# Two feed-forward inputs whose first four units leave PSUM before the scale is known

## The chip, the cores and the metric

The kernel runs on one core of a Trainium2 chip. The metric is the device time of one execution in microseconds (us), and the runs shown are medians of whole executions. A profiled execution has a time of its own and, inside it, a span from the first to the last instruction.

## The reference, cut to what matters

Each of two layers runs a token mixer and then a SwiGLU channel mixer, each wrapped in two RMS norms:

```
def rms_norm(x, g):
    y = x * lax.rsqrt(jnp.mean(x * x, axis=-1, keepdims=True) + EPS)
    return y * g

def swiglu(h, w_in, w_out):
    g, u = jnp.split(h @ w_in, 2, axis=-1)
    return (jax.nn.silu(g) * u) @ w_out

for li in range(2):
    ...                                   # token mixer m
    x = x + rms_norm(m, g[1])
    f = swiglu(rms_norm(x, g[2]), ffn_w_in[li], ffn_w_out[li])
    x = x + rms_norm(f, g[3])
```

The width is 1024, the feed-forward width 2816 (22 tiles of 128), and there are 576 tokens: 512 of the prompt and 64 of the samples. Everything is float32.

## The kernel before, in words

**Layout.** Activations stand transposed, with the features on the 128 partitions and the 576 tokens along the row. A weight tile of 1024 by 128 is one unit: eight steps `k` over the features. Each product is made of three matmuls on split operands, a high part and a low remainder of the weights (`whi`, `wlo`) and of the activations (`hh`, `hl`). A unit writes a pair of PSUM banks, one for each half of the tokens (288 columns each), so it takes 2 x 8 x 3 = 48 matmuls. Four pairs, 0 to 3, cover the eight banks.

**The scale.** The norm ahead of the feed-forward input has a gain per feature, which is folded into `hh` and `hl`, and a factor per token, one over the root mean square. That factor is applied after the matmul. It is found so: ScalarE squares `x`, VectorE adds the squares up in `acc`, TensorE sums `acc` over the partitions (`token_sums`, ten small matmuls in the trace), ScalarE takes the root (`std_of`), VectorE inverts it and puts it on the diagonal of a matrix (`diag_of`), TensorE multiplies ones by that diagonal (`spread`, ten matmuls), and ScalarE copies the result into `rb`, the factor repeated on every partition (`rb_of`, semaphore `rb_ready`).

**The feed-forward input (FI0 for layer 0, FI1 for layer 1).** It makes 44 tiles in three parts. `first_tiles` runs units `n` to `n+3` while the normed activations are still being made, one `k` at a time, in lockstep with VectorE (`low`, `normed`, `add_squares`). Its last three steps run unit by unit, and `token_sums` stands after the first of these four, `spread` after the third. Then come units `n+4` to `n+7` (`tile_unit`), plain ones too. The other 36 tiles are made as 18 pairs of a gate tile and an up tile by a scheme of seven products (`seven`), whose weights need sums (`pair_sums`, `pair_last_sum`) and whose activations need sums (`ssum`, then `shi` by ScalarE and `slo` by VectorE, `x_lo`). The pair loop runs its own split of weights one pair ahead (`pair_hi`, `pair_lo`).

**How a unit leaves PSUM.** `ffn_evict` on VectorE multiplies the pair of banks by `rb` and writes SBUF: gate tiles (c = 0, 1) into `ftile`, up tiles (c = 2, 3) into `tmp`. ScalarE applies SiLU to the gate tile (`silu`), and GpSimd multiplies the two (`plain` in `ffn_gate`).

**What sets the order.** Each engine runs its own program in the order in which it is written; semaphores are the only link. `split_hi` (ScalarE) makes the high part of a weight unit once it has landed and its slot is free, `split_lo` (VectorE) the low part; `lo_ready` tells both TensorE and the load queue. The loads of the first pair's weights (`pair_load(0)`) wait until `split_lo(n+5)` is done, those of the second until `split_lo(n+7)` is done. VectorE comes to the weight sums of the first pair only behind `split_lo(n+7)` and the eviction of unit `n+4`. At the other place with `first_tiles`, the recurrent input RI, nothing is changed.

## Time and profile before

| what | us |
|---|---|
| median of 3 runs (1556.48 to 1561.97) | 1561.72 |
| the profiled execution | 1562.96 |
| its span | 1561.4 |
| TensorE busy | 1513.6 |
| VectorE busy | 1073.9 |
| ScalarE busy | 696.4 |
| GpSimd busy | 339.3 |

The mean clock granted to TensorE is 0.982 of full. TensorE is busy almost throughout, so what matters is found in the few places where it waits or runs at the lower clock. FI0's first units, with the start of its pairs, lie between 518 and 605 us of the span, FI1's between 1126 and 1212 us.

### The profile page before, as it was taken

The page shows a single profiled execution, that of the slowest core. Times are in us where ns is not written, and L with a number is a line of the kernel's source. Part 1 is how long each engine was busy: PE and PEld are TensorE (multiplying, and loading weights), DVE is VectorE, ACT ScalarE, POOL GpSimd, SP SyncE. Part 2 cuts the span into 40 slices and gives each one's busy share as a digit, 9 for nine tenths or more (in the row PEclk, how much of TensorE's full clock was granted, in tenths as well). Part 3 has the DMA queues.
Part 4 walks back from the last instruction along what each step waited for, and adds up shares of the span by engine and source line. Part 5 has one row for each costly group of instructions (what it writes and reads, how often), then busy time and mean ns, then how long its engine had stood idle before and what let it go on. Part 6 is the DMA issues. An engine that isn't in the chain of part 4 may idle for free.

```text
span 1561.4 us, 28472 instructions
## 1 busy us (share of the span) xinstructions
PE 1513.6 (97%) x10818; PEld 1487.4 (95%) x10818; DVE 1073.9 (69%) x1477; ACT 696.4 (45%) x1098; POOL 339.3 (22%) x300
## 2 busy tenths in 40 slices
PE   7999999999999999999999999997999999999997
PEld 7999999999999899999999998997989999999996
DVE  6454666766343789999953548858579999975434
ACT  5344432224342564555552434383545555554433
POOL 0100033333000332222210014528033222220002
PEclk9999999999999999999999999998999999999998
DMA  6322233232223112323142241221302333323211
GB/s 234 103 80 68 76 107 93 80 97 85 81 84 93 42 55 82 108 81 107 54 149 68 82 122 41 69 65 58 94 15 81 100 89 99 89 95 108 93 31 65
DMA packets 170507, 133.48 MB, mean 85 GB/s; under 512 B 4888, under 2 KB 147504, under 8 KB 170292
## 3 DMA queue, kind: packets, MB, share of 16 engines
q1 hardware_dynamic: 168756, 128.30, 27.6%
q0 software_dynamic: 1664, 3.95, 0.9%
q8 instruction: 63, 1.03, 0.3%
q14 instruction: 24, 0.20, 0.0%
HBM read 128.92 MB, written 3.29 MB: 85 GB/s over the span
## 4 chain that ended last, share of the span: by engine, by line
PE 83%; DVE 8%; ACT 3%; POOL 3%; issue 2%; DMA 1%; SPq 0%; ACTq 0%; DVEq 0%; POOLq 0%
PE ps L536 57%; PE ps L825 25%; DVE acc L1319 1%; DVE hl L1350 1%; POOL wide L1951 1%; DVE slo L1698 1%; DVE yb L1563 1%; DVE wide L1563 1%; DMA stage<-in_ffn_w_in_dram 1%; DVE acc L1329 1%; ACT whi L937 1%; DVE wlo L1633 0%; ACT wide L1263 0%; POOL sout L1950 0%; DVE mixc L1616 0%
## 5 line engine op out<-in xcount | busy, mean ns | idle before, releaser
L536 PE MATMUL ps<-hh,whi 128*128 128x288 f32 x2112 | 554.9, 301 | 19.6 <-DVE hl L1350 6.7
L536 PE MATMUL ps<-hh,wlo 128*128 128x288 f32 x2112 | 546.2, 297 | 0.0
L536 PE MATMUL ps<-hl,whi 128*128 128x288 f32 x2112 | 545.4, 297 | 0.0
L536 PEld LDWEIGHTS ps<-hh,whi 128*128 128x128 f32 x2112 | 374.6, 191 | 27.9 <-issue 13.9
L536 PEld LDWEIGHTS ps<-hl,whi 128*128 128x128 f32 x2112 | 374.4, 191 | 0.5
L536 PEld LDWEIGHTS ps<-hh,wlo 128*128 128x128 f32 x2112 | 374.5, 191 | 0.0
L1302 DVE TENSOR_TENSOR wlo<-stage,whi 128x1024 fp32r<-128x1024 f32 (+2 forms) x168 | 196.4, 1175 | 252.6 <-ACT whi L937 252.2
L937 ACT ACTIVATE whi<-stage 128x1024 fp32r<-128x1024 f32 (+2 forms) x168 | 165.3, 994 | 391.6 <-PE ps L536 372.6
L825 PE MATMUL ps<-shi,whi 128*128 128x288 f32 x576 | 171.8, 298 | 5.7 <-ACT tmp L1175 5.7
L825 PE MATMUL ps<-slo,whi 128*128 128x288 f32 x576 | 172.1, 299 | 0.0
L825 PE MATMUL ps<-shi,wlo 128*128 128x288 f32 x576 | 171.9, 298 | 0.0
L1166 ACT ACTIVATE whi<-mixc 128x512 fp32r<-128x512 f32 x144 | 90.4, 629 | 84.3 <-PE ps L825 72.6
L825 PE MATMUL ps<-hh,whi 128*128 128x288 f32 x432 | 127.3, 295 | 0.0
L825 PE MATMUL ps<-hh,wlo 128*128 128x288 f32 x432 | 127.1, 294 | 0.0
L825 PE MATMUL ps<-hl,whi 128*128 128x288 f32 x432 | 127.0, 294 | 0.0
L1633 DVE TENSOR_TENSOR wlo<-stage,whi 128x512 fp32r<-128x512 f32 x108 | 116.0, 1075 | 4.0
L825 PEld LDWEIGHTS ps<-shi,whi 128*128 128x128 f32 x576 | 109.8, 191 | 6.1 <-issue 6.1
L825 PEld LDWEIGHTS ps<-shi,wlo 128*128 128x128 f32 x576 | 110.0, 191 | 0.0
L825 PEld LDWEIGHTS ps<-slo,whi 128*128 128x128 f32 x576 | 109.8, 191 | 0.0
L1917 POOL TENSOR_TENSOR tmp<-tmp,rb 128x576 f32<-128x576 f32 x36 | 51.5, 1431 | 226.8 <-DVE tmp L1673 226.8
L536 PE MATMUL ps<-wlo,hh 128*128 128x384 f32 (+1 forms) x320 | 100.1, 337 | 0.0
L1633 DVE TENSOR_TENSOR wlo<-mixc,whi 128x512 fp32r<-128x512 f32 x144 | 94.7, 676 | 0.0
(197 smaller groups left out, 2295.6 us busy)
## 6 DMA issues: line engine op xcount, KB each, us to landing
stage<-in_ffn_w_in_dram SPq DMA_DIRECT2D x88, 512.0 KB, 4.1
stage<-in_ffn_w_out_dram SPq DMA_DIRECT2D x40, 512.0 KB, 4.4
stage<-in_gm_w_in_dram SPq DMA_DIRECT2D x32, 384.0 KB, 3.9
stage<-in_gm_w_in_dram SPq DMA_DIRECT2D x24, 512.0 KB, 3.7
stage<-in_gm_w_out_dram SPq DMA_DIRECT2D x24, 512.0 KB, 3.8
stage<-in_rg_w_in_dram SPq DMA_DIRECT2D x16, 512.0 KB, 4.1
stage<-in_rg_w_out_dram SPq DMA_DIRECT2D x8, 512.0 KB, 3.8
wide<-in_x_prompt_dram SPq DMA_DIRECT2D x2, 1024.0 KB, 7.4
```

What stands on the lines that cost most here:

```text
L536: return pe.matmul(out, w, x, start=start, stop=stop)
L825: return pe.matmul(out, w, x, start=start, stop=stop, skip_group_check=True)
L937: act.activation(whi[:, s, 0:width], stage[:, s, 0:width], ACT.Copy).then_inc(hi_ready, 1)
L1166: act.activation(hslot(whi, o), src, ACT.Copy).then_inc(s_hi, 1)
L1302: dve.tensor_tensor(wlo[:, s, 0:width], stage[:, s, 0:width], whi[:, s, 0:width].bitcast(F32), ALU.subtract).then_inc(lo_ready, 1)
L1319: dve.tensor_tensor(acc[:, at], acc[:, at], tmp[:, r % 3, at], ALU.add).then_inc(sq_added, 1)
L1329: dve.tensor_tensor(acc[:, half(h)], acc[:, half(h)], tmp[:, r % 3, half(h)], ALU.add).then_inc(psq_added, 1)
L1350: dve.scalar_tensor_tensor(hl[:, k, at], xT[:, k, at], gain(layer, i, k), hh[:, k, at].bitcast(F32), ALU.mult, ALU.subtract).then_inc(h_lo, 1)
L1563: dve.scalar_tensor_tensor(y, y, gain(*POST_GAIN[p], k), rb[:, half(h)] if h or k else PBC(0), ALU.mult, ALU.mult)\
L1633: dve.tensor_tensor(hslot(wlo, o), src, hslot(whi, o).bitcast(F32), ALU.subtract).then_inc(s_lo, 1)
L1698: dve.tensor_tensor(slo(j), ssum(j), shi[:, j].bitcast(F32), ALU.subtract).then_inc(sx_lo, 1)
L1917: pool.tensor_tensor(u, u, rb[:, :], ALU.mult).then_inc(u_scaled, 1)
```

## The change

In both feed-forward inputs, and not in RI:

- TensorE runs the end of `first_tiles` without `token_sums` and `spread`. `token_sums` now stands in the middle of unit `n+4`, between the halves of its tokens, and `spread` behind that unit. The banks that they write change (`TOK`, `BC`), so they wait for those pairs to be copied out.
- ScalarE copies the four pairs of banks, unscaled, into SBUF as the units end, with `split_hi(n+5)` in between, and takes the root only after that.
- VectorE does `split_lo(n+4)` and `split_lo(n+5)` before `diag_of`. When `rb` is there it multiplies the four copies by it, from SBUF to SBUF; SiLU and GpSimd's first products wait for that (`raw_scaled`).
- Unit `n+6` waits for `rb`, because the banks that `spread` wrote are its own.

The core of the diff:

```
             def BC(j, c):
                 if j == 0:
                     return psf[:, 6 * BANK + c * P:6 * BANK + min((c + 1) * P, TT)]
-            return ps[:, c, HT:HT + P] if c < NC else ps[:, 0, HT + P:HT + P + TS]
+            at = 4 * (j % 2)
+            return ps[:, at + c, HT:HT + P] if c < NC else ps[:, at, HT + P:HT + P + TS]
...
-                    if m == 0:
+                    if m == 0 and name == "RI":
                         token_sums(j)
-                    if m == 2:
+                    if m == 2 and name == "RI":
                         spread(j)
...
             def ffn_in(name, layer):          # TensorE
                 first_tiles(name)
+                j = PRE[name]
+                def sums_of_tokens():
+                    pe.wait_ge(pair_free[3], free0[name][3] + 1)
+                    token_sums(j)
                 for c in range(4):
-                    tile_unit(base[name] + 4 * (PLAIN - 1) + c, c, PLAIN - 1 + free0[name][c], False)
+                    if c == 2:
+                        pe.wait_ge(rb_ready, j + 1)
+                    tile_unit(base[name] + 4 * (PLAIN - 1) + c, c, PLAIN - 1 + free0[name][c], False,
+                              between=sums_of_tokens if c == 0 else None)
+                    if c == 0:
+                        pe.wait_ge(pair_free[2], free0[name][2] + 1)
+                        spread(j)
...
-                std_of(j)                     # ScalarE, end of first_tiles
-                split_hi(n + 4)
+                if name == "RI":
+                    std_of(j)
+                    split_hi(n + 4)
+                else:
+                    split_hi(n + 4)
+                    for c in range(4):
+                        act.wait_ge(unit_done, n + c + 1)
+                        act.activation(halves(ftile(c if c < 2 else 8 + c)), pair(c), ACT.Copy).then_inc(pair_free[c], 1)
+                        if c == 1:
+                            split_hi(n + 5)
+                    std_of(j)
                 rb_of(j)
...
+                    if k == KD - 1 and name != "RI":      # VectorE, end of first_tiles
+                        split_lo(n + 4)
                     add_squares(j, k)
+                if name != "RI":
+                    split_lo(n + 5)
                 diag_of(j)
-                split_lo(n + 4)
+                if name == "RI":
+                    split_lo(n + 4)
                 dve.wait_ge(rb_ready, j + 1)
...
                 for c in range(4):            # VectorE, ffn_in
-                    if c == 3:
-                        split_lo(n + 5)
-                    ffn_evict(name, 0, c, g0, first=True)
+                    dve.wait_ge(pair_free[c], free0[name][c] + 1)
+                    w = ftile(c if c < 2 else 8 + c)
+                    dve.tensor_tensor(w if c < 2 else tmp[:, c - 2, :], w, rb[:, :], ALU.mult).then_inc(raw_scaled, 1)
                 split_lo(n + 6)
                 split_lo(n + 7)
                 ffn_evict(name, 1, 0, g0)
```

VectorE's program at the end of `first_tiles` and the start of `ffn_in` in FI0, before; `wlo<-stage,whi` is a `split_lo`, `ps` is PSUM, and the last row is the first of the first pair's weight sums:

```order
L1350 SCALAR_TENSOR_TENSOR hl<-xT,par,hh 128x288 [waits h_hi_ready]
L1319 TENSOR_TENSOR acc<-acc,tmp 128x288 [waits squares_ready,squares_added]
L1319 TENSOR_TENSOR acc<-acc,tmp 128x288 [waits squares_ready]
L1334 RECIPROCAL rtok<-std 128x5 [waits std_ready]
L1336 TENSOR_TENSOR tmp<-ident,rtok 128x640 [waits rtok_ready]
L1302 TENSOR_TENSOR wlo<-stage,whi 128x1024 [waits weights_hi_ready]
L1500 TENSOR_TENSOR ffg<-ps,rb 128x576 [waits unit_done,rb_ready]
L1500 TENSOR_TENSOR ffg<-ps,rb 128x576 [waits unit_done]
L1500 TENSOR_TENSOR tmp<-ps,rb 128x576 [waits unit_done]
L1302 TENSOR_TENSOR wlo<-stage,whi 128x1024 [waits weights_hi_ready] x2
L1500 TENSOR_TENSOR ffg<-ps,rb 128x576 [waits unit_done]
L1615 TENSOR_TENSOR mixc<-stage 128x512 [waits pair_weights_landed0]
```

The same stretch in the changed kernel:

```order
L1380 SCALAR_TENSOR_TENSOR hl<-xT,par,hh 128x288 [waits h_hi_ready]
L1332 TENSOR_TENSOR wlo<-stage,whi 128x1024 [waits weights_hi_ready]
L1349 TENSOR_TENSOR acc<-acc,tmp 128x288 [waits squares_ready,squares_added]
L1349 TENSOR_TENSOR acc<-acc,tmp 128x288 [waits squares_ready]
L1364 RECIPROCAL rtok<-std 128x5 [waits std_ready]
L1366 TENSOR_TENSOR tmp<-ident,rtok 128x640 [waits rtok_ready]
L1719 TENSOR_TENSOR ffg<-ffg,rb 128x576 [waits pair_free0,rb_ready]
L1719 TENSOR_TENSOR ffg<-ffg,rb 128x576 [waits pair_free1]
L1719 TENSOR_TENSOR tmp<-ffg,rb 128x576 [waits pair_free2]
L1332 TENSOR_TENSOR wlo<-stage,whi 128x1024 [waits weights_hi_ready] x2
L1530 TENSOR_TENSOR ffg<-ps,rb 128x576 [waits unit_done]
L1649 TENSOR_TENSOR mixc<-stage 128x512 [waits pair_weights_landed0]
```

Two low parts of weights moved ahead of the root's inverse, and the four multiplications behind the wait for `rb` read SBUF twice instead of PSUM and SBUF; everything from `split_lo(n+6)` on keeps its place behind them.

ScalarE's program in the same stretch, before; `whi<-stage` is a `split_hi`, the table load belongs to the first SiLU:

```order
L976 ACTIVATE tmp<-xT 128x288
L947 ACTIVATE std<-ps,epsc 128x5 [waits tok_done]
L937 ACTIVATE whi<-stage 128x1024 [waits unit_done,weights_landed0]
L954 ACTIVATE rb<-ps 128x512 [waits bc_done]
L955 ACTIVATE rb<-ps 128x64
L1154 ACT_TABLE_LOAD
```

And in the changed kernel:

```order
L994 ACTIVATE tmp<-xT 128x288
L955 ACTIVATE whi<-stage 128x1024 [waits unit_done,weights_landed0]
L1172 ACTIVATE ffg<-ps 128x576 [waits unit_done] x2
L955 ACTIVATE whi<-stage 128x1024 [waits unit_done,weights_landed1]
L1172 ACTIVATE ffg<-ps 128x576 [waits unit_done] x2
L965 ACTIVATE std<-ps,epsc 128x5 [waits tok_done]
L972 ACTIVATE rb<-ps 128x512 [waits bc_done]
L973 ACTIVATE rb<-ps 128x64
L1184 ACT_TABLE_LOAD
L1184 ACTIVATE ffg<-ffg 128x576 [waits first_tiles_scaled] x2
```

The root now stands behind four copies and two high parts, and the SiLU of a tile waits for its multiplication.

## Rows read from the trace of the kernel before

**Rows 1.** The page's first part: busy time, share of the span, instructions

```profile
PE 1513.6 (97%) x10818; PEld 1487.4 (95%) x10818; DVE 1073.9 (69%) x1477; ACT 696.4 (45%) x1098; POOL 339.3 (22%) x300
```

**Rows 2.** The chain that ended last, FI0: start, length, what

```profile
564.71 5.31 DMA stage<-in_ffn_w_in_dram
...
592.36 1.82 DVE mixc L1615
595.28 196.02 PE ps L825 x1464
```

**Rows 3.** TensorE's timeline: start, length, tiles, count, idle before and its releaser

```profile
552.27 1.17 PE L536 MATMUL ps<-ones,acc 128*128 128x1 f32 x10
...
557.31 1.41 PE L536 MATMUL ps<-tmp,ones 128*128 128x128 f32 x10
...
560.41 0.37 PE L536 MATMUL ps<-hh,whi 128*128 128x288 f32 x1 [0.28 <-DVE ffg L1500]
...
566.85 0.29 PE L536 MATMUL ps<-hh,whi 128*128 128x288 f32 x1
...
595.28 0.58 PE L825 MATMUL ps<-shi,whi 128*128 128x288 f32 x1 [2.84 <-ACT tmp L1175]
...
1203.13 0.58 PE L825 MATMUL ps<-shi,whi 128*128 128x288 f32 x1 [2.88 <-ACT tmp L1175]
```

**Rows 4.** Stretches: length, TensorE busy (matmuls), granted clock, DMA share, GB/s

```profile
80.00:88.00 8.00, 8.00 (x52) 1.00 0.01 2
...
552.00:560.00 8.00, 8.00 (x50) 0.79 0.00 0
...
592.00:600.00 8.00, 5.16 (x30) 0.79 0.48 131
...
1200.00:1208.00 8.00, 5.12 (x22) 0.64 0.48 131
```

**Rows 5.** ScalarE's timeline in FI0

```profile
559.25 0.22 ACT L955 ACTIVATE rb<-ps 128x64 f32<-128x64 f32 x1
...
561.95 2.94 ACT L937 ACTIVATE whi<-stage 128x1024 fp32r<-128x1024 f32 x3
564.79 5.43 ACT L1194 ACTIVATE yb<-xT,par 128x576 f32<-128x576 f32 x8
```

**Rows 6.** VectorE's timeline in FI0, and one row of FI1

```profile
559.50 1.42 DVE L1500 TENSOR_TENSOR ffg<-ps,rb 128x576 f32<-128x576 f32 x2 [3.54 <-ACT rb L955]
...
564.84 3.59 DVE L1302 TENSOR_TENSOR wlo<-stage,whi 128x1024 fp32r<-128x1024 f32 x2
...
570.04 0.69 DVE L1615 TENSOR_TENSOR mixc<-stage 128x512 f32<-128x512 f32 x1 [0.95 <-DMA stage<-in_ffn_w_in_dram]
570.65 3.16 DVE L1616 TENSOR_TENSOR mixc<-stage 128x512 f32<-128x512 f32 x1
...
577.72 0.75 DVE L1500 TENSOR_TENSOR ffg<-ps,rb 128x576 f32<-128x576 f32 x1
...
1177.82 0.69 DVE L1615 TENSOR_TENSOR mixc<-stage 128x512 f32<-128x512 f32 x1 [0.90 <-DMA stage<-in_ffn_w_in_dram]
```

**Rows 7.** GpSimd's timeline in FI0

```profile
561.73 1.43 POOL L1904 TENSOR_TENSOR ffg<-ffg,tmp 128x576 f32<-128x576 f32 x1 [12.16 <-DVE tmp L1500]
565.06 2.29 POOL L1904 TENSOR_TENSOR ffg<-ffg,tmp 128x576 f32<-128x576 f32 x1 [1.89 <-DVE tmp L1500]
570.30 2.97 POOL L1908 TENSOR_TENSOR wide<-yb 128x1152 f32<-128x1152 f32 x1 [2.95 <-ACT yb L1194]
577.88 2.69 POOL L1910 TENSOR_TENSOR mixc<-yb,wide 128x1152 f32<-128x1152 f32 x1 [4.61 <-DVE wide L1694]
```

**Rows 8.** Groups by line and shape: busy, mean ns of one, idle before

```profile
L1360 DVE TENSOR_TENSOR hl<-ffg,hh 128x576 fp32r<-128x576 f32 x8 | 6.0, 752 | 0.4 <-ACT hh L1008 0.4
...
L1250 ACT ACTIVATE yb<-ps,hba 128x576 f32<-128x576 f32 x8 | 5.7, 737 | 1.1 <-PE ps L536 0.9
```

More of the change, by code:

```diff
@@ L163, in TOK @@
         def TOK(j):
-            return ps[:, 0, BANK - NT:BANK] if j else ps[:, 7, HT:HT + NT]
+            if j == 0:
+                return ps[:, 7, HT:HT + NT]
+            return ps[:, 7 if j % 2 else 0, BANK - NT:BANK]
         def BC(j, c):
@@ L315, in trunk_kernel @@
         u_scaled = sem("u_scaled")
+        raw_scaled = sem("first_tiles_scaled")
         ffn_gated = sem("ffn_gated")
@@ L553, in one_half, with by_half @@
                 return mm(o, lo_w, hh[:, k, half(h)], False, last)
-            def by_half(m, s):
+            def by_half(m, s, between=None):
                 for h in range(2):
+                    if h and between:
+                        between()
                     for k in range(KD):
@@ L805, in first_tiles, with tile_unit @@
                     last.then_inc(unit_done, 1)
-                    if m == 0:
+                    if m == 0 and name == "RI":
                         token_sums(j)
-                    if m == 2:
+                    if m == 2 and name == "RI":
                         spread(j)
-            def tile_unit(n, m, freed, last_unit, i=0, per=0):
+            def tile_unit(n, m, freed, last_unit, i=0, per=0, between=None):
                 pe.wait_ge(lo_ready, i * per + (n + 1))
@@ L814, in tile_unit @@
                 if not last_unit:
-                    last = by_half(m, slot(n))
+                    last = by_half(m, slot(n), between)
                 for k in range(KD if last_unit else 0):
@@ L953, in rb_of @@
                 else:
-                    act.activation(rb[:, 0:T].rearrange("p (c n) -> p c n", c=NC), ps[:, 0:NC, HT:HT + P], ACT.Copy)
+                    act.activation(rb[:, 0:T].rearrange("p (c n) -> p c n", c=NC), ps[:, 4 * (j % 2):4 * (j % 2) + NC, HT:HT + P], ACT.Copy)
                 act.activation(rb[:, T:TT], BC(j, NC), ACT.Copy).then_inc(rb_ready, 1)
@@ L1146, in first_tiles @@
                     square(j, k)
-                std_of(j)
-                split_hi(n + 4)
+                if name == "RI":
[9 more added lines that the diff above has]
+                    std_of(j)
                 rb_of(j)
             def silu(name, i, c):
-                act.wait_ge(pair_free[c], i + (free0[name][c] + 1))
+                if i == 0:
+                    act.wait_ge(raw_scaled, 4 * (PRE[name] // 2) + c + 1)
+                else:
+                    act.wait_ge(pair_free[c], i + (free0[name][c] + 1))
                 w = ftile(i * 2 + c)
@@ L1190, in ffn_in @@
                 silu(name, 0, 1)
-                for c in (5, 6, 7):
+                for c in (6, 7):
                     split_hi(n + c)
@@ L1590, in first_tiles, with ffn_evict @@
                     low(name, 1, k)
+                    if k == KD - 1 and name != "RI":
+                        split_lo(n + 4)
                     add_squares(j, k)
+                if name != "RI":
+                    split_lo(n + 5)
                 diag_of(j)
-                split_lo(n + 4)
+                if name == "RI":
+                    split_lo(n + 4)
                 dve.wait_ge(rb_ready, j + 1)
-            def ffn_evict(name, i, c, gated0, first=False):
+            def ffn_evict(name, i, c, gated0):
                 n = base[name] + c
@@ L1601, in ffn_evict @@
                 else:
-                    if not first:
-                        dve.wait_ge(ffn_gated, i * 2 + (gated0 + c - 3))
+                    dve.wait_ge(ffn_gated, i * 2 + (gated0 + c - 3))
                     times_rb(tmp[:, c - 2, :], c).then_inc(pair_free[c], 1)
@@ L1901, in plain @@
                         pool.wait_ge(f_act, KF * layer + 2 * i + c + 1)
-                        pool.wait_ge(pair_free[2 + c], i + free0[name][2 + c] + 1)
+                        if i == 0:
+                            pool.wait_ge(raw_scaled, 4 * layer + 3 + c)
+                        else:
+                            pool.wait_ge(pair_free[2 + c], i + free0[name][2 + c] + 1)
                         w = ftile(i * 2 + c)
```

## The prediction

> **What bounds the kernel now.** I read the busy shares first, then the chain of waits, then the timelines of the engines where the chain leaves TensorE. TensorE is busy 97% of the span [rows 1], so an edit can only win where TensorE waits or runs slowly, and can only lose by making it wait longer. The chain leaves TensorE in each feed-forward input (FI0, FI1) and comes back to it at the first pair: the load of the pair's weights, VectorE's sums of the second pair's weights, and TensorE going on at 595.28 us [rows 2]. The reader should see two losses there.
>
> The first is at the join of `first_tiles` and unit `n+4`. `token_sums` starts at 552.27, `spread` at 557.31, and unit `n+4` waits 0.28 us for VectorE's eviction before it starts at 560.41 [rows 3]. In this stretch the granted clock averages 0.79 over 8 us [rows 4]: with levels 1.2 and 2.4 GHz that is 0.42 x 8 = 3.4 us at the lower one, so 1.7 us are lost.
>
> The second is the stall of 2.84 us ahead of 595.28, and of 2.88 us ahead of 1203.13 in FI1 [rows 3]. It is put down to ScalarE's copy of the third product. That copy stands on ScalarE behind a high part which needs the first weight sum of the second pair, the VectorE work at 592.36 to 594.18 [rows 2]. So what ends last is VectorE's program from 570.04 on, where it starts the first pair's weight sums. From there to 594.18 it works without a break that a view shows. It started at 570.04 because the load came then, 0.95 us after it was free [rows 6].
>
> FI1 repeats FI0: its weight sums start at 1177.82 and its pairs go on at 1203.13 [rows 3, 6], 607.8 and 607.85 us later. I work FI0 out and count it twice.
>
> **The change, part by part.** *When `rb` is ready.* Before: 559.25 + 0.22 = 559.47 [rows 5], 0.75 us after `spread` ended (557.31 + 1.41 = 558.72) [rows 3]. After: from 552.27, where the first unit of `first_tiles` is done as before, TensorE has 27 matmuls of the other three units and 48 of unit `n+4` ahead of the end of `spread`. A unit of 48 takes 566.85 - 560.41 = 6.44 us [rows 3], 0.134 each, so 75 take 10.06. With `token_sums` 1.17, `spread` 1.41 and the same 0.75, `rb` is there at 565.66, which is 6.2 us later. This takes the clock as full throughout.
>
> *ScalarE's four copies.* A PSUM read of 576 columns costs 0.74 us [rows 8], so four copies and two high parts of 0.98 (2.94 for three [rows 5]) take 4.9 us between 552.4 and about 558, while TensorE is in units `n+1` to `n+4`. They cost nothing; without that cover they would delay the root by up to 3 us.
>
> *VectorE's four multiplications.* From SBUF such an operation takes 0.752 us [rows 8]; from PSUM two took 1.42 [rows 6]. So the source itself gains nothing.
>
> *The two low parts moved ahead of `rb`.* `split_lo(n+5)` is done near 557 instead of 564.2, so the first pair's load, 5.3 us in the chain [rows 2], lands near 562.5. VectorE's wait of 0.95 us for it goes. But VectorE takes the weight sums only in its order, so what counts is when it gets there.
>
> *From `rb` to the weight sums.* Before, 570.04 - 559.47 = 10.57 us. After, count from `rb` = 0. The multiplications end near 0.8, 1.45, 2.1 and 2.8. ScalarE's table load and two SiLUs lie alongside; its first high part started at 561.95 - 559.47 = 2.48 [rows 5], so `n+6` is ready at 3.5 and `n+7` at 4.5. GpSimd's first product needs the third multiplication; alone it takes 1.43 [rows 7].
>
> Now VectorE and GpSimd meet. A weight sum of 0.69 us by the row ahead of it took 3.16 and ended at 573.81 [rows 6], just after GpSimd's 570.30 + 2.97 = 573.27 [rows 7]; two low parts took 3.59 around a GpSimd product [rows 6, 7], which is 1.43 more than 2 x 1.08. In the same trace an eviction from PSUM at 577.72 took its plain 0.75 [rows 6] although a GpSimd operation started at 577.88 [rows 7]. So the engines take turns where VectorE reads SBUF twice, not where it reads PSUM. The Trainium skill, "SBUF — State Buffer", section "SBUF: two separate sides", says it as an exclusive lock between VectorE with two SBUF inputs and GpSimd, in which the loser is blocked for the whole instruction; by that rule the moved multiplications, once PSUM reads, now join the queue, and the trace agrees (3.16 against 0.69).
>
> Taking turns: product 0 from 2.8 to 4.2, `split_lo(n+6)` to 5.3, product 1 to 6.75, `split_lo(n+7)` to 7.85, the eviction of unit `n+4` 0.66 more (568.43 to 569.09, where the idle of 0.95 starts [rows 6]): the sums start at 8.5. Never colliding: `split_lo(n+7)` from 4.5 to 5.6, and 6.3 with the eviction. I take 8.5, since both rows of collisions show it.
>
> *Sum.* 6.2 + 8.5 - 10.57 = 4.1 us later per input (1.9 without collisions). What follows is VectorE work in the same order, with one long GpSimd operation across it as before: the gained activations are ready 9.8 us after `rb` (4.4 + 5.43 [rows 5]), against 10.75, so GpSimd meets the last weight sum rather than the second, for the same 2.5 us. The whole row moves by 4.1, and TensorE goes on at 599.4 instead of 595.28. TensorE itself would reach its first pair at 552.27 + 10.06 + 1.17 + 1.41 + 3 x 6.44 = 584.2, 2.0 us earlier than 560.41 + 4 x 6.44 = 586.2; that gain, made of the clock's 1.7 and the wait of 0.28, is spent waiting.
>
> Twice 4.1 is 8.2 on the profiled execution's 1562.96 us (span 1561.4 and 1.6 around it): 1571.2. That execution lay 1.2 above the median of 1561.72, so I forecast 1570 for a median. After each stall the clock comes back late: the stretches of 0.79 and 0.64 [rows 4] hold 3.4 and 5.8 us at the lower level, about 1.4 and at least 2.4 us lost once idle time is taken off. I leave that equal, with 1.5 us either way.
>
> **The rivals.**
> - *No collisions.* GpSimd's products fall into VectorE's idle gaps: 1.9 per input, 3.8 in all, 1565.5. For it: VectorE does idle from 2.8 to 3.5. Against it: the product is longer than that gap.
> - *The clock still falls* at the end of `first_tiles`, now ahead of `rb`: 1.7 more per input, 11.6 in all, 1573. For it: the waits of TensorE just ahead of 552 remain. Against it: the small `token_sums` directly behind them are gone, and where sums and `spread` stand in dense work, as at 80 to 88 us, the clock stays at 1.00 [rows 4].
> - *Faster: TensorE's own work sets the end.* Then 2.0 per input is won, and with the stall and the slow clock behind it gone too, 2 x (2.0 + 2.86) + 1.4 + 2.4 = 13.5: between 1558 and 1548. It decides if VectorE starts the weight sums at or ahead of 570.04, that is if `rb` comes no more than 10.57 - 8.5 = 2.1 us later than before. For it: the load is there 7.5 us earlier. Against it: 48 matmuls stand ahead of `spread` that did not.
> - *A new wait ahead of unit `n+6`*, on `rb` and on `split_lo(n+6)`: that is done at 565.66 + 5.3 = 571.0, and TensorE comes at 564.91 + 6.44 = 571.35. A miss of a few tenths would vanish in the later stall.
>
> **How the numbers follow.** A difference of about 0.5%, 7.8 us, is what a measurement of this kernel can tell from none; the bound is 1569.5, close to my forecast. Chances: the forecast 0.5 (1567 to 1572.5), no collisions 0.2, the clock still falling 0.15, faster 0.1, anything else 0.05. The forecast splits about 0.3 slower to 0.2 same; with the clock case and the rest slower is 0.5; same is 0.2 + 0.2 = 0.4; faster 0.1. The range leaves out the faster case and the far end of the clock case: 1562 to 1575.
>
> **What would show it.** Right: `rb` 13.4 us after the end of the first unit in `first_tiles` instead of 7.2; no wait for the first pair's load; the first weight sum near 574 in FI0; the multiplications or low parts stretched to over 1.2 us beside GpSimd; TensorE's waits in the first pair adding up to some 8 to 9 us instead of 2.84; full clock from 552 to 584. Wrong: weight sums that start at 570 or earlier, or a pair that goes on at or ahead of 595.

## The result, and the profile after

The changed kernel takes 1568.79 us (median of 5 runs, 1567.15 to 1569.23) against 1559.82 for the kernel before (5 runs, 1556.48 to 1561.97). The ratio is 1.0058 with a 95% interval of 1.0044 to 1.0073: slower by 9.0 us or 0.58%, just over the 0.5% of the prediction; no change at all lies outside the interval. The profiled execution took 1568.8 us, its span is 1567.3.

The page's first part of the changed kernel answers to [rows 1].

```profile
PE 1511.8 (96%) x10818; PEld 1484.4 (95%) x10818; DVE 1074.4 (69%) x1477; ACT 700.0 (45%) x1106; POOL 337.9 (22%) x300
```

TensorE does the same 10818 matmuls in 1.8 us less busy time, in a span that is 5.9 us longer. So the time went into waits, and the chain says which ones. The chain of waits of the changed kernel in FI0 (start, length, what):

```profile
552.43 13.02 PE ps L540 x98
...
569.74 4.01 DVE wlo L1332 x2
...
576.26 3.05 DVE mixc L1659
...
596.52 1.81 DVE mixc L1649
...
599.43 196.59 PE ps L831 x1464
```

In [rows 2] the chain left TensorE for a load of weights. Here it stays on TensorE for 98 matmuls, up to the end of `spread`, and then mostly on VectorE, with short pieces on ScalarE, up to the first weight sum of the second pair. The load is gone from it. TensorE's timeline of the changed kernel (start, length, tiles, count, idle before and its releaser) shows where that is paid:

```profile
551.34 0.40 PE L540 MATMUL ps<-hh,whi 128*128 128x288 f32 x1 [1.04 <-DVE hl L1380]
...
559.71 1.17 PE L540 MATMUL ps<-ones,acc 128*128 128x1 f32 x10
...
564.03 1.41 PE L540 MATMUL ps<-tmp,ones 128*128 128x128 f32 x10
...
586.61 0.40 PE L831 MATMUL ps<-hh,whi 128*128 128x288 f32 x1 [1.88 <-DVE wlo L1667]
...
590.39 0.37 PE L831 MATMUL ps<-shi,whi 128*128 128x288 f32 x1 [0.34 <-DVE slo L1732]
...
599.43 0.58 PE L831 MATMUL ps<-shi,whi 128*128 128x288 f32 x1 [5.63 <-ACT tmp L1205]
...
1162.38 0.40 PE L540 MATMUL ps<-hh,whi 128*128 128x288 f32 x1 [1.05 <-DVE hl L1380]
...
1210.48 0.58 PE L831 MATMUL ps<-shi,whi 128*128 128x288 f32 x1 [5.63 <-ACT tmp L1205]
```

The wait of 0.28 us ahead of unit `n+4` [rows 3] is gone. TensorE is at its first pair at 586.61 - 1.88 = 584.73 us and now waits 1.88 + 0.34 + 5.63 = 7.85 us there, where it waited 2.84.

The two executions are not in step: TensorE's last long wait for VectorE's `hl` in `first_tiles` ended at 550.67 before and at 551.34 after, for reasons ahead of the change. The two rows of before, in FI0 and FI1:

```profile
550.67 0.40 PE L536 MATMUL ps<-hh,whi 128*128 128x288 f32 x1 [1.04 <-DVE hl L1350]
...
1158.49 0.40 PE L536 MATMUL ps<-hh,whi 128*128 128x288 f32 x1 [1.03 <-DVE hl L1350]
```

So I measure each input from the end of that wait to the start of the matmul behind the last stall in the first pair. Before it is 595.28 - 550.67 = 44.61 us in FI0 and 44.64 in FI1. After it is 599.43 - 551.34 = 48.09 and 1210.48 - 1162.38 = 48.10. **Each input is 3.5 us longer**, 6.9 us for both. The table of the experiments uses this distance, and calls it the stage.

The granted clock of the changed kernel (stretch: length, busy TensorE with matmuls, weight loads, VectorE, ScalarE, GpSimd, then the clock, DMA share, GB/s):

```profile
552.00:560.00 8.00, 7.57 (x59) 7.57 (x58) 3.57 (x5) 4.19 (x6) 0.00 (x0) 1.00 0.12 32
560.00:568.00 8.00, 8.00 (x62) 7.81 (x63) 2.79 (x5) 2.76 (x5) 0.00 (x0) 1.00 0.37 101
568.00:576.00 8.00, 8.00 (x63) 8.00 (x62) 7.25 (x8) 7.99 (x12) 4.20 (x2) 1.00 0.09 27
576.00:584.00 8.00, 8.00 (x62) 8.00 (x61) 7.93 (x6) 3.39 (x5) 4.64 (x2) 1.00 0.39 106
...
592.00:600.00 8.00, 2.37 (x16) 2.17 (x15) 8.00 (x10) 1.36 (x3) 1.71 (x1) 0.79 0.43 120
...
1163.00:1171.00 8.00, 7.57 (x58) 7.52 (x58) 3.61 (x5) 4.19 (x6) 0.00 (x0) 1.00 0.13 36
```

At the end of `first_tiles` the clock holds its 2.4 GHz, where [rows 4] had 0.79. So the change does win something there. In 592 to 600 TensorE works 2.37 of 8 us: that is where it is spent, while VectorE is busy for all 8.

ScalarE's timeline, against [rows 5]:

```profile
556.17 1.21 ACT L1172 ACTIVATE ffg<-ps 128x576 f32<-128x576 f32 x2
560.91 0.27 ACT L965 ACTIVATE std<-ps,epsc 128x5 f32<-128x5 f32 x1 [3.52 <-PE ps L540]
...
565.97 0.22 ACT L973 ACTIVATE rb<-ps 128x64 f32<-128x64 f32 x1
...
568.67 1.99 ACT L955 ACTIVATE whi<-stage 128x1024 fp32r<-128x1024 f32 x2
570.57 5.43 ACT L1224 ACTIVATE yb<-xT,par 128x576 f32<-128x576 f32 x8
```

VectorE's timeline, against [rows 6]:

```profile
561.21 0.19 DVE L1364 RECIPROCAL rtok<-std 128x5 f32<-128x5 f32 x1 [3.67 <-ACT std L965]
...
566.22 1.43 DVE L1719 TENSOR_TENSOR ffg<-ffg,rb 128x576 f32<-128x576 f32 x2 [3.96 <-ACT rb L973]
567.57 1.42 DVE L1719 TENSOR_TENSOR tmp<-ffg,rb 128x576 f32<-128x576 f32 x2
569.74 4.01 DVE L1332 TENSOR_TENSOR wlo<-stage,whi 128x1024 fp32r<-128x1024 f32 x2 [0.76 <-ACT whi L955]
...
574.34 0.68 DVE L1649 TENSOR_TENSOR mixc<-stage 128x512 f32<-128x512 f32 x1
...
576.26 3.05 DVE L1659 TENSOR_TENSOR mixc<-stage,mixc 128x512 f32<-128x512 f32 x1
```

GpSimd's timeline, against [rows 7]:

```profile
568.46 4.20 POOL L1941 TENSOR_TENSOR ffg<-ffg,tmp 128x576 f32<-128x576 f32 x2 [18.22 <-DVE tmp L1719]
576.07 2.69 POOL L1945 TENSOR_TENSOR wide<-yb 128x1152 f32<-128x1152 f32 x1 [3.40 <-ACT yb L1224]
```

Read the three together. `rb` is there at 565.97 + 0.22 = 566.19. Ahead of it VectorE stands idle twice, 3.67 us for the root and 3.96 us for `rb`, while the things it will have to do next (the low parts of `n+6` and `n+7`, the weight sums) stand behind `rb` in its order. Then all of it comes at once: the low parts take 4.01 us, where "small products" below has 2.36, beside GpSimd's two products, which take 4.20 instead of 2 x 1.43. The weight sums start at 574.34, with no wait for their load, 4.30 us later than before (3.63 once the 0.67 of the start is taken off).

### The profile page after: what moved, and what is told of

Read it like the earlier page. It is cut to its first block, busy times and chain, and to the rows that moved or that the text cites. A ratio compares the mean times of both kernels' runs of the same rounds, so it can differ in the third digit from the quotient of the medians.

```text
span 1567.3 us, 28484 instructions
## 1 busy us (share of the span) xinstructions
PE 1511.8 (96%) x10818; PEld 1484.4 (95%) x10818; DVE 1074.4 (69%) x1477; ACT 700.0 (45%) x1106; POOL 337.9 (22%) x300
## 4 chain that ended last, share of the span: by engine, by line
PE 83%; DVE 8%; ACT 3%; POOL 3%; issue 2%; DMA 0%; SPq 0%; ACTq 0%; DVEq 0%; POOLq 0%
PE ps L540 58%; PE ps L831 25%; DVE acc L1349 1%; DVE hl L1380 1%; DVE slo L1732 1%; POOL wide L1988 1%; DVE yb L1593 1%; DVE wide L1593 1%; DVE acc L1359 1%; ACT whi L955 1%; DVE wlo L1332 1%; DVE wlo L1667 0%; ACT wide L1293 0%; POOL sout L1987 0%; DVE mixc L1659 0%
```

## The experiments

**Theories.** A: VectorE's order is the cause. The root and `rb` hold VectorE up, what the first pair needs stands behind them, and the collisions with GpSimd stretch it; the late place of the sums is harmful only through that order. Rivals: B, the late place itself costs, since `rb` can't be had sooner and everything needs it; C, the copies and the scaling from SBUF cost; D, the collisions alone are the cost, and without them the change would be nearly free. The recorded expectations were written with letters of their own: what they call rivals B and C is what each of them says in words, and not the B and C of this list.

All kernels ran with runs of the kernel before beside them on the same chip. "Stage" is the distance defined above, FI0 and FI1, from two rows of TensorE's timeline each; the last column is the change against before in the medians. The first four experiments ran on one chip, the next three on a second and the last two on a third, so between these groups the last column is the fairer comparison.

| run | median us | ratio to before, 95% | stage FI0 / FI1 | us against before |
|---|---|---|---|---|
| before (profiled) | | | 44.61 / 44.64 | |
| after | 1568.79 | 1.0058 (1.0044 to 1.0073) | 48.09 / 48.10 | +9.0 |
| sums back | 1555.26 | 0.9971 (0.9959 to 0.9982) | 41.80 / 43.19 | -4.7 |
| sums later still | 1574.91 | 1.0095 (1.0070 to 1.0121) | 51.26 / 51.23 | +14.9 |
| small products | 1566.36 | 1.0045 (1.0031 to 1.0059) | 47.27 / 47.29 | +6.4 |
| splits first | 1562.79 | 1.0019 (1.0008 to 1.0030) | 45.40 / 45.40 | +2.8 |
| sums back, reordered | 1556.46 | 0.9984 (0.9973 to 0.9995) | 43.27 / 41.96 | -3.1 |
| before, reordered | 1554.62 | 0.9965 (0.9955 to 0.9975) | 42.33 / 42.42 | -4.9 |
| late sums, idle time filled | 1555.81 | 0.9977 (0.9965 to 0.9990) | 42.00 / 42.19 | -3.8 |
| before, sums ahead | 1551.91 | 0.9956 (0.9938 to 0.9974) | no stall there | -7.1 |
| copies, sums ahead | 1553.02 | 0.9964 (0.9953 to 0.9975) | 41.00 / 41.44 | -6.0 |

Where an interval lies wholly on one side of 1, I call the run faster or slower, though most differ from before by less than 0.5%; they have more runs behind them than the comparison that the prediction had in mind.

### Sums back

The token sums and `spread` return to their old places and banks; the copies and the scaling in SBUF stay, and the low parts of `n+4` and `n+5` stay ahead of `rb`. The order around the root goes back with the sums: ScalarE takes the root ahead of the copies, and VectorE makes the low parts behind it. New waits come with the old banks: `spread` waits for the first two copies, and unit `n+4` for `rb`.

```
-                    if m == 0 and name == "RI":
+                    if m == 0:
                         token_sums(j)
-                    if m == 2 and name == "RI":
+                    if m == 2:
+                        if name != "RI":
+                            for f in range(2):
+                                pe.wait_ge(pair_free[f], free0[name][f] + 1)
                         spread(j)
...
-                    if c == 2:
+                    if c == 0:
                         pe.wait_ge(rb_ready, j + 1)
...
                     std_of(j)                     # ScalarE: the root first, then the copies
+                    split_hi(n + 4)
+                    copy_out(0)
+                    copy_out(1)
+                    split_hi(n + 5)
+                    copy_out(2)
                 rb_of(j)
+                if name != "RI":
+                    copy_out(3)
...
-                    if k == KD - 1 and name != "RI":      # VectorE: low parts behind the root
-                        split_lo(n + 4)
                     add_squares(j, k)
+                diag_of(j)
+                split_lo(n + 4)
                 if name != "RI":
                     split_lo(n + 5)
-                diag_of(j)
-                if name == "RI":
-                    split_lo(n + 4)
```

> The changed kernel with one part undone: token sums and spread stand at their old places inside the first tiles; ScalarE's four copies and the four multiplications from SBUF to SBUF stay. Theory A (VectorE's order: the first pair goes on about 25 us after VectorE starts the first pair's weight sums, and that start hangs on when rb is ready): rb is back near 559.5 us, the weight sums start some 8.2 us later, near 567.7, ahead of the 570.0 of before, the stall of 2.84 us shrinks to about 0.5 to 1, and the time is 4 to 8 us below before, 13 to 17 us below the changed kernel. Rival B (the copies, the multiplications that read SBUF twice and their collisions with GpSimd are what costs): the time stays 5 to 9 us above before. Rival C (token sums and spread in the middle of dense matmuls are what costs TensorE): the time is that of before within 1.5 us.

Measured: 1555.26 us, 4.7 below before and 13.5 below after. So the loss comes with the new place of the sums as long as VectorE's order is as it is, and not with copies and scaling: rival C can't be the loss. The time is as expected, and so is the start of the weight sums (567.74 against 567.7); the stall, which was to shrink to 0.5 to 1 us, did not: it is 1.89 and 1.94. TensorE's rows behind the stall and the clock in a stretch of 8 us behind the last long wait, in FI0 and in FI1:

```profile
593.03 0.37 PE L832 MATMUL ps<-shi,whi 128*128 128x288 f32 x1 [1.89 <-ACT tmp L1207]
...
1196.94 0.37 PE L832 MATMUL ps<-shi,whi 128*128 128x288 f32 x1 [1.94 <-ACT tmp L1207]
```

```profile
552.00:560.00 8.00, 7.67 (x57) 7.36 (x58) 5.67 (x9) 5.12 (x9) 0.00 (x0) 1.00 0.01 3
...
1156.00:1164.00 8.00, 8.00 (x50) 7.81 (x50) 4.78 (x7) 5.37 (x10) 0.00 (x0) 0.79 0.09 20
```

The stall is there in both inputs, so TensorE still waits for the others. FI0 kept the clock and FI1 lost it, in one execution of one program: the stage differs by 43.19 - 41.80 = 1.39 us, which is a price for what [rows 4] showed as 0.79. VectorE's largest idle time behind `rb` is now for ScalarE's high part of `n+6`:

```profile
563.58 3.57 DVE L1334 TENSOR_TENSOR wlo<-stage,whi 128x1024 fp32r<-128x1024 f32 x2 [2.10 <-ACT whi L952]
```

### Sums later still

`token_sums` goes behind unit `n+4` and `spread` into the middle of unit `n+5`, half a unit later each.

```
                     tile_unit(base[name] + 4 * (PLAIN - 1) + c, c, PLAIN - 1 + free0[name][c], False,
-                              between=sums_of_tokens if c == 0 else None)
+                              between=spread_now if c == 1 else None)
                     if c == 0:
-                        pe.wait_ge(pair_free[2], free0[name][2] + 1)
-                        spread(j)
+                        sums_of_tokens()
```

> The changed kernel with token sums and spread another half unit later each (sums behind unit n+4, spread in the middle of unit n+5): rb comes 24 matmuls, 3.2 us, later. Theory A: the weight sums and the first pair move by the same 3.2 us per input, so 6.4 us more than the changed kernel, about 1575. Rivals B and C: the same work at another place, so the changed kernel's time within 1.5 us.

Measured: 1574.91 us, 6.1 above after, as expected. The stage is 3.17 us longer than after's in FI0 and 3.13 in FI1 for a `spread` that stands 24 matmuls, 3.2 us, further back: lateness goes through to the pair one for one. That speaks for A and B alike. TensorE also waits ahead of unit `n+6` here, 2.61 us in each input; the row of FI0:

```profile
571.80 0.37 PE L540 MATMUL ps<-hh,whi 128*128 128x288 f32 x1 [2.61 <-issue]
```

The profile names no releaser, but VectorE starts the low part of `n+6` only at 570.11. That is the prediction's new wait ahead of `n+6`. It adds nothing of its own, since the distance grows only by the lateness.

### Small products

GpSimd's first two products of each input are made on 8 of their 576 columns, and the other 568 are left out, so that they hardly meet VectorE.

```
+                        cols = slice(0, 8) if i == 0 else slice(0, TT)
-                        pool.tensor_tensor(w, w, tmp[:, c, :], ALU.mult).then_inc(ffn_gated, 1)
+                        pool.tensor_tensor(w[:, cols], w[:, cols], tmp[:, c, cols], ALU.mult).then_inc(ffn_gated, 1)
```

> The changed kernel in which GpSimd's first two gate products of each feed-forward input cover 8 of 576 columns (the rest of these two tiles stays unmultiplied). The collisions of VectorE's low parts with GpSimd go. The sum of the prediction prices them at 2.2 us per input, 4.4 in all, so about 1564.5. But the activation sums also wait for ScalarE's gained activations, 9.8 us after rb, and with that as the bound only about 0.7 us per input comes back, 1.4 in all: about 1567.5. Rival B, with collisions as the whole cost: back to before, about 1560.

Measured: 1566.36 us, 2.4 below after. The weight sums do start 6.5 us after `rb` (at 571.95, with `rb` at 565.45) instead of 8.15. But the stage shrinks by 0.82 us only. VectorE's timeline and, below it, GpSimd's show where the rest went:

```profile
575.28 1.36 DVE L1726 TENSOR_TENSOR wide<-yb 128x1152 f32<-128x1152 f32 x1 [0.72 <-ACT yb L1224]
576.68 3.73 DVE L1728 TENSOR_TENSOR wide<-wide,yb 128x1152 f32<-128x1152 f32 x1
```

```profile
575.33 3.86 POOL L1946 TENSOR_TENSOR wide<-yb 128x1152 f32<-128x1152 f32 x1 [6.73 <-ACT yb L1224]
```

VectorE has to wait 0.72 us for ScalarE's gained activations, and the next long GpSimd operation now meets the second activation sum: 3.73 us for what takes 1.36. A collision that is taken out comes back at the next operation that both want. The time lies between the two that were expected, 1564.5 if the collisions were the price and 1567.5 if ScalarE's activations bound. Rival D falls: without the first collisions the change still costs 2 x 2.7 us in the stage. This run moves a collision rather than removing all of them, but the rows of the two kernels say the same: two low parts and the stretched weight sum took 3.59 + 3.16 = 6.75 us before [rows 6] and 4.01 + 3.05 = 7.06 after. Collisions cost the changed kernel 0.3 us more than before there, of 3.5.

### Splits first

The high and low parts of units `n+6` and `n+7` go ahead of the root, into the idle time of ScalarE and VectorE.

```
+                    split_hi(n + 6)               # ScalarE, behind the copies
+                    split_hi(n + 7)
                     std_of(j)
...
-                for c in (6, 7):                  # ScalarE, behind the SiLUs
-                    split_hi(n + c)
...
                     split_lo(n + 5)               # VectorE
+                    split_lo(n + 6)
+                    split_lo(n + 7)
                 diag_of(j)
...
-                split_lo(n + 6)                   # VectorE, behind rb
-                split_lo(n + 7)
                 ffn_evict(name, 1, 0, g0)
```

> The changed kernel with the high and low parts of units n+6 and n+7 made ahead of the root, in the time in which ScalarE and VectorE idle for rb. Theory A: about 2.5 us less per input between rb and the end of the activation sums, so the first pair goes on near 597 instead of 599.4 and the time is about 5 us below the changed kernel, near 1564. Rivals B and C: no change against the changed kernel, within 1.5 us.

Measured: 1562.79 us, 6.0 below after, where about 5 was expected. The stage is 45.40 in both inputs, 2.7 shorter each, 5.4 in all. TensorE's two rows of FI0:

```profile
550.62 0.40 PE L540 MATMUL ps<-hh,whi 128*128 128x288 f32 x1 [1.03 <-DVE hl L1380]
...
596.02 0.58 PE L831 MATMUL ps<-shi,whi 128*128 128x288 f32 x1 [5.65 <-ACT tmp L1207]
```

Nothing but the order of work on two engines was changed: A.

### Sums back, reordered

"Sums back" with ScalarE's high parts of `n+6` and `n+7` and its gained activations ahead of the SiLUs, three of the gained activations ahead of the root, and GpSimd's activation sums ahead of its products.

```
+                    gained(name, 0, 3)            # ScalarE
                     std_of(j)
...
-                silu(name, 0, 0)
-                silu(name, 0, 1)
                 for c in (6, 7):
                     split_hi(n + c)
+                gained(name, 3, KD)
+                silu(name, 0, 0)
+                silu(name, 0, 1)
...
-                plain(0)                          # GpSimd: to behind the activation sums
                 pool.wait_ge(g_made, layer + 1)
```

> The kernel of e1 (sums and spread at their old places, copies kept) with ScalarE's high parts of units n+6 and n+7 and its gained activations ahead of the SiLUs, three of the gained ones ahead of the root, and GpSimd's activation sums ahead of its first products. Theory A (VectorE's program up to the second pair's weight sums is the bound): VectorE no longer idles 2.1 us for the high part of n+6, the stall of 1.9 us in the first pair falls under 1, the time is 2 to 4 us below e1, near 1552. Rival: the first pair hangs on something else by now (ScalarE's copy of a product, TensorE's own work), and the time is that of e1 within 1 us.

Measured: 1556.46 us, no better than "sums back", where 2 to 4 us less were expected. VectorE's timeline, and GpSimd's below it, show why:

```profile
566.18 0.76 DVE L1537 TENSOR_TENSOR ffg<-ps,rb 128x576 f32<-128x576 f32 x1 [1.98 <-PE ps L538]
...
577.52 1.92 DVE L1671 TENSOR_TENSOR wlo<-stage,whi 128x512 fp32r<-128x512 f32 x1
```

```profile
576.34 4.40 POOL L1945 TENSOR_TENSOR ffg<-ffg,tmp 128x576 f32<-128x576 f32 x2
```

VectorE no longer waits for ScalarE's high part of `n+6`. It comes to the eviction of unit `n+4` sooner than TensorE has made that unit, and stands 1.98 us there instead, with the weight sums behind it. And the products that GpSimd now makes later meet VectorE's low parts (1.92 for 0.68).

### Before, reordered

The same order in the kernel before: no copies, evictions from PSUM, `split_lo(n+5)` ahead of `rb`.

```
                 diag_of(j)                        # VectorE
                 split_lo(n + 4)
+                if name != "RI":
+                    split_lo(n + 5)
                 dve.wait_ge(rb_ready, j + 1)
...
                 for c in range(4):
-                    if c == 3:
-                        split_lo(n + 5)
                     ffn_evict(name, 0, c, g0, first=True)
```

> The kernel before, without ScalarE's copies and without the multiplications from SBUF to SBUF, but with the early low part of n+5 and the order of e5. If the copies are worth nothing and e1's gain came from the low parts ahead of rb alone, the time is that of e5 within 1.5 us. If leaving PSUM early matters (unit n+4 waits for the first eviction, 0.28 us, and the clock falls there), it is 1 to 4 us above e5, near 1555. In both cases below before.

Measured: 1554.62 us, 1.8 below the same order with copies, on the same chip; both cases of the expectation missed, which had it within 1.5 us or slower. It beats before and after. So in this order the copies out of PSUM cost rather than give: with the clock lost, the stage is 43.27 with them (FI0 of the run above) and 42.33 and 42.42 without. That the order alone made "sums back" faster than before is likely by this, but "sums back" without its copies was not run. VectorE's idle time for unit `n+4` is the largest left, and TensorE's stall is small. Rows of VectorE's timeline and of TensorE's:

```profile
564.94 0.76 DVE L1508 TENSOR_TENSOR ffg<-ps,rb 128x576 f32<-128x576 f32 x1 [2.52 <-PE ps L536]
```

```profile
590.90 0.37 PE L825 MATMUL ps<-shi,whi 128*128 128x288 f32 x1 [0.56 <-ACT tmp L1185]
```

### Late sums, idle time filled

The changed kernel with its late sums, and with everything that doesn't need `rb` put ahead of the wait for it: low parts of `n+5` to `n+7`, weight sums and activation sums on VectorE, high parts and gained activations on ScalarE, activation sums on GpSimd.

```
                     split_lo(n + 5)               # VectorE, ahead of the root
+                    split_lo(n + 6)
+                    split_lo(n + 7)
                 diag_of(j)
...
-                for c in range(4):                # the scaling, the low parts and the eviction
-                    dve.wait_ge(pair_free[c], free0[name][c] + 1)
...
-                ffn_evict(name, 1, 0, g0)
                 pair_sums(layer, 0)
                 pair_last_sum(layer, 0)
...
+                dve.wait_ge(rb_ready, PRE[name] + 1)      # behind the activation sums
+                for c in range(4):
+                    dve.wait_ge(pair_free[c], free0[name][c] + 1)
...
+                ffn_evict(name, 1, 0, g0)
```

> The changed kernel, sums and spread in and behind unit n+4 as it has them, but with VectorE's, ScalarE's and GpSimd's idle time ahead of rb filled: low parts of n+5 to n+7, the first pair's weight sums and the activation sums all stand ahead of the wait for rb. Theory A: rb stays near 565.5 us, but only the multiplications, evictions and the split of the activation sums are behind it; the first pair goes on near 593 instead of 599.4, and the time is 12 to 15 us below the changed kernel, near 1555, below before. Rivals B and C (the copies, the multiplications or the place of the small matmuls cost by themselves): the time stays 5 us or more above before.

Measured: 1555.81 us, 13.0 below after, 3.8 below before, as expected. VectorE's timeline has the first weight sum and two of the multiplications by `rb`, GpSimd's an activation sum beside them, TensorE's the stall:

```profile
562.15 0.69 DVE L1657 TENSOR_TENSOR mixc<-stage 128x512 f32<-128x512 f32 x1 [0.91 <-DMA stage<-in_ffn_w_in_dram]
...
569.72 3.90 DVE L1734 TENSOR_TENSOR ffg<-ffg,rb 128x576 f32<-128x576 f32 x2
```

```profile
569.88 3.12 POOL L1953 TENSOR_TENSOR mixc<-yb,wide 128x1152 f32<-128x1152 f32 x1 [3.29 <-DVE wide L1729]
```

```profile
592.31 0.37 PE L831 MATMUL ps<-shi,whi 128*128 128x288 f32 x1 [2.25 <-ACT tmp L1216]
```

`token_sums` at 558.69 and `spread` at 563.01 are as late as in the changed kernel, and `rb` too, at 565.17, but the weight sums no longer wait for it: they start 3.0 us ahead of it. This is the run that tells A from B: the loss of 9 us is not the late place by itself; what stood behind it was most of it. It also keeps the clock at 1.00 in both inputs.

The late place is not quite free. The nearest kernel with early sums, "copies, sums ahead" below, has a stage of 41.00 and 41.44, about 0.9 us less per input, though the two orders are not the same throughout. And the multiplications from SBUF do meet GpSimd in this order: two take 3.90 us, where two took 1.43 in the changed kernel.

### Sums ahead, without and with copies

The two reordered kernels with early sums, and with the weight sums and activation sums ahead of the eviction of unit `n+4` on VectorE, where it stood idle 2.52 and 1.98 us.

```
+                pair_sums(layer, 0)
+                pair_last_sum(layer, 0)
+                dve.wait_ge(g_made, layer + 1)
+                dve.tensor_tensor(ssum(0), ...)
+                dve.tensor_tensor(ssum(1), ...)
                 ffn_evict(name, 1, 0, g0)
-                pair_sums(layer, 0)
-                pair_last_sum(layer, 0)
-                dve.wait_ge(g_made, layer + 1)
-                dve.tensor_tensor(ssum(0), ...)
-                dve.tensor_tensor(ssum(1), ...)
```

Without copies:

> The kernel before with the order of the earlier run (no copies out of PSUM, no scaling in SBUF), and with the weight sums and activation sums put ahead of the eviction of unit n+4 on VectorE. There VectorE stood idle 2.52 us for TensorE's unit n+4 in the run before this one, and TensorE's join waits were 0.56 and 0.93 us per input. If VectorE's order holds the chain: the idle time is filled, the two waits of TensorE per input shrink, 1 to 3 us less than the 1554.6 of that run, so 1552 to 1553.5. If VectorE is no longer what the join waits for (TensorE's own arrival or ScalarE's activations bind): within 1 us of 1554.6.

With copies:

> The same order with the change's ScalarE copies and scaling in SBUF kept, sums early. VectorE stood idle 1.98 us for unit n+4 and TensorE waited 2.0 us at the join in the earlier run of this with the sums behind n+4 (1556.5). If VectorE's order holds the chain: 2 to 4 us less, 1552.5 to 1554.5. If the scaling products beside GpSimd's price it: about 1556, 2 to 3 us above the version without copies. Copies are worth something only if this comes out below the version without them.

Measured: 1551.91 us without copies and 1553.02 with them, on one chip, 2.7 and 3.4 below the same kernels with the sums behind `n+4`, which ran on another chip; against before, which ran beside each, it is 2.2 and 2.9. That is what was expected if VectorE's order holds the chain, the first 0.1 us below its range. Without copies, rows of VectorE's timeline, of the stretches and of TensorE's timeline:

```profile
562.42 0.68 DVE L1625 TENSOR_TENSOR mixc<-stage 128x512 f32<-128x512 f32 x1
...
571.39 0.76 DVE L1508 TENSOR_TENSOR ffg<-ps,rb 128x576 f32<-128x576 f32 x1 [0.54 <-PE ps L536]
```

```profile
584.00:592.00 8.00, 8.00 (x63) 8.00 (x62) 8.00 (x11) 4.06 (x8) 1.74 (x1) 1.00 0.48 131
```

```profile
594.55 0.37 PE L825 MATMUL ps<-hh,whi 128*128 128x288 f32 x1 [0.92 <-DVE tmp L1679]
```

Of VectorE's 2.52 us idle ahead of an eviction 0.54 are left, further on. The stall behind ScalarE's copy of the third product is gone in both inputs, TensorE works all of 584 to 592, and 0.92 us behind it is what is left. The lowest median is therefore that of the kernel before in another order, without the change. Its runs lie between 1548.84 and 1555.38, too far apart to tell it surely from "before, reordered" or from the one with copies.

## Why the prediction was right, step by step

The forecast was 1570 us, slower, by late weight sums. Measured against its own steps:

| step | forecast | measured |
|---|---|---|
| `rb`, counted from the end of the last long wait | 6.2 us later | 6.05 (566.19 - 551.34 = 14.85 against 559.47 - 550.67 = 8.80) |
| from `rb` to the weight sums | 8.5 | 574.34 - 566.19 = 8.15 |
| from the weight sums to TensorE going on | 25.24, as before | 25.09 |
| shift of the pair, each input | +4.1 | +3.48 and +3.46 |
| TensorE at its first pair | 584.2 | 584.73, or 584.06 less the 0.67 of the start |
| its waits there | 8 to 9 | 7.85 |
| clock from 552 to 584 | full | 1.00 |

**What was right.** The cause, its place and nearly its size: `rb` later by the 75 matmuls, the copies hidden (the last ends at 557.38, and ScalarE then idles 3.52 us for the sums), the load no longer waited for, the two low parts stretched beside GpSimd. GpSimd's next operation does meet the last weight sum (3.05 us at 576.26) in place of the second. TensorE's gain, the clock and the wait of 0.28, was real and was spent waiting: in "late sums, idle time filled" the clock is kept as well, and the stage is 6 us shorter than in the changed kernel.

Of the lock in the Trainium skill, "SBUF — State Buffer", section "SBUF: two separate sides", the trace of the changed kernel shows both directions: VectorE's low parts 4.01 us for two, and GpSimd's products 4.20 for two of 1.43. With the products cut to 8 columns the same low parts took 2.36 together. One after the other the four would take 2 x 1.43 + 2.36 = 5.22 us, and they take from 568.46 to 573.75, which is 5.29. So the measurements agree with an exclusive turn for a whole instruction. The prediction had the moved multiplications join that queue too; in the changed kernel they did not stretch (1.43 and 1.42 for two), in "late sums, idle time filled" two of them did (3.90).

**What was mis-sized.** The term of 4.1 us per input is 3.5. Of the 0.6, 0.15 are in `rb` and 0.35 in the way to the weight sums, where I started GpSimd's first product 2.8 us after `rb`, behind all four multiplications, and it started at 2.27, behind the third; 0.15 lie behind the weight sums. A low part alone was reckoned at 1.08 and measured 1.18 (2.36 for two).

**A row misread.** The prediction has sums and `spread` in dense work at 80 to 88 us. That stretch holds only `spread`, at 80.74; the ten `token_sums` of that norm start at 36.48, and the clock of 32 to 40 us is 1.00 as well, so the argument stands.

**The base.** Twice 3.47 is 6.9, and the profiled executions differ by 5.8: 0.67 of the start more, 0.26 less between the two inputs, and 1.45 less behind FI1's last stall. Of the 1.45, 0.84 lie in the 1464 matmuls that start there (197.41 us before, 196.57 after): one starts every 0.24 us for the first 24 before and for the first 16 after. The rest is not traced. In FI0 the same stretch went the other way (196.02 and 196.59), so leaving the clock behind the stalls equal was right to 0.3 us for the sum. The medians differ by 9.0 because more runs of before put its median 3.1 us below its profiled execution, where I had reckoned with 1.2. Beside the first experiments, one execution of before had a span of 1555.1 us at a mean clock of 0.988 and another 1561.4 at 0.983, so its time moves with the clock that it is granted; where in the program, no trace of those shows. The profiled execution of before lost the clock in both inputs; at the 1.31 and 1.39 us that one loss costs in two runs above, an execution that keeps it in both would be about 2.7 us shorter, an estimate that is near the 3.1.

So the closeness of 1570 to 1568.79 is partly luck: the forecast of the profiled execution, 1571.2, was 2.4 too high (1.3 in the two stages, the rest in the three differences just named), and 1.2 was taken off for a median that turned out equal to it. The 9.0 between the medians is near the forecast 8.2 because of where the runs of before lie; what the change did to the two stages is 6.9.

**The rivals.** No collisions: its 1.9 us more per input could not have come about even then, since "small products" reaches the early weight sums (6.5 against my 6.3) and still gives back only 0.8, to ScalarE's activations and a later collision. The clock falling ahead of `rb`: it did not; its price, reckoned at 1.7 us per input, was 1.31 and 1.39 in two runs that kept it in one input and lost it in the other, and 0.44 in a third. TensorE's own work setting the end: its point was `rb` no more than 2.1 us later, which rests on the kernel's order; the filled order beat before with an `rb` as late as in the changed kernel. A new wait ahead of unit `n+6`: none in the rows of the changed kernel, 2.61 us in "sums later still", without a cost of its own.

## What to carry to other kernels

To free a buffer earlier, or to move a small step off the busiest engine, wins only what the next wait leaves of it: look for what stands behind that step in the order of every other engine, since an engine that waits for a scale holds up work that does not need the scale. Before a dependence is moved later, put ahead of it, on each engine that will wait, whatever is ready by then; here that was worth about 13 us, and the move itself gave nothing that the same reordering did not give without it. Where two engines take turns, count the collision as moved rather than removed until a run shows the end of the chain earlier.

## What the runs showed of the hardware that was not expected

- The clock behind the last long wait of `first_tiles` is not fixed by the kernel. With the ten small `token_sums` close behind that wait, it was 0.79 over 8 us (from 1 us behind the end of the wait) in 8 of 12 inputs profiled (before and five experiments) and 1.00 in the other 4, in some kernels in one input and not in the other. With the sums behind dense matmuls it was 1.00 in all 10 inputs. Within one execution the two cases differ by 1.39 us ("sums back") and 1.31 ("sums back, reordered") in the stage, and by only 0.44 in "copies, sums ahead"; why less there is not shown.
- ScalarE's copy of 576 columns out of PSUM took 1.17 to 1.21 us for two, 0.6 each, against the 0.74 of [rows 8] by which I had costed it.
- Two GpSimd products on 8 columns took 0.87 us together, against 1.43 for one on 576 [rows 7]: cut to a 72nd of its width, a product still costs 0.4 us.
